# Expert stage of a two-block network: seven weight slabs in the ring, gated sums into the residual, tokens gathered for two experts at once

### What is the reference?

```python
def expert_choice_moe(xn, w_router, w_gate, w_up, w_down):
    cap = EC_CAPACITY_FACTOR * T // N_EXPERTS            # 64
    aff = jax.nn.softmax((xn @ w_router).astype(jnp.float32), axis=-1)
    g, idx = lax.top_k(jnp.swapaxes(aff, 1, 2), cap)
    xs = xn[bidx, idx]
    hid = jax.nn.silu(jnp.einsum('becd,edf->becf', xs, w_gate)) * jnp.einsum('becd,edf->becf', xs, w_up)
    y = jnp.einsum('becf,efd->becd', hid, w_down) * g[..., None].astype(xn.dtype)
    return jnp.zeros_like(xn).at[bidx, idx].add(y)

def second_block(...):
    ...
        x = x + gt1 * mixed
        hf = rms_norm_2(x, g_ffn[l]) * (1 + sc2) + sh2
        x = x + gt2 * expert_choice_moe(hf, w_router[l], w_gate[l], w_up[l], w_down[l])
    return rms_norm_2(x, g_final)
```

### What does the change do?

The ring gets a fourth slot for the whole program. In the expert stage it has seven: the four, two pieces of `region`, and `hT`; their turn follows the order in which they come free, and the router's weights have a tile of their own. The sums of the experts go into the residual `x`, with each expert's output multiplied by the gate row; `moe` is gone. Tokens are gathered as rows for two experts at once (eight matmuls of 512 columns, a copy on ScalarE, eight transposes, the modulation). The last pair's results are spread in two halves of the columns, the first of them between the last two slabs; the final norm's squares are made by halves. The load of the hyena gain is moved behind an event of the second long convolution, and the scratch for descriptors is set to 2048. Left out below: the new layout of the expert stage's tiles, the split of the choice, `pe_turn`, `act_turn`, `gate_halves`, and moved addresses in the hyena stage.

```diff
--- before
+++ after
@@ -31,7 +31,7 @@
 NEG = -1e30
 LAM0 = 0.8 - 0.6 * math.exp(0.0)
 SLAB_N = 512
-N_SLABS = 3
+N_SLABS = 4
 N_BANKS = 8
 BANK = 512
 RPB_ROWS, RPB_COLS = 15, 31
@@ -186,6 +186,8 @@
         self.region = self.tile("region", [P, REGION])
         self.slab_ring.append(self.region[:, REGION - DC * SLAB_N:])
         self.slab_ring.append(self.hT[:, :, :].rearrange("p c n -> p (c n)"))
+        self.slab_ring.append(self.region[:, REGION - 2 * DC * SLAB_N:REGION - DC * SLAB_N])
+        self.slab_ring.append(self.tile("router", [P, DC * N_EXP]))
         self.vecs = self.tile("vecs", [P, DC, 32])
         self.pick = self.tile("pick", [P, 3])
         self.mods = self.tile("mods", [P, 2, 48, 2])
...
@@ -1908,8 +1910,8 @@
     k.ev.same(("slab_read", "dft"), "back_psum", 1, TT_X - 1)
     k.ev.same(("slab_read", "taps"), "taps", 1, TT_X - 1, 1)
     k.ev.same(("slab_read", "first_filter"), "yi", 0, 1)
-    first, second, third = k.slab_turn
-    k.slab_turn = [third, second, first]
+    fourth, first, second, third = k.slab_turn
+    k.slab_turn = [fourth, third, second, first]
 
 
 def sp_claim(sp, k, key):
@@ -2178,7 +2180,8 @@
         if order == 0:
             for c in range(TT_X):
                 pool_taps(pool, k, sb, 1, c)
-            pool.wait_ge(*k.ev("half", "K", 1, 3, 1))
+        else:
+            pool.wait_ge(*k.ev("yi", 1, 1))
             pool.dma_start(sb.gain_row, k.A["hyena_norm_g_2"][0].partition_broadcast(P)).then_inc(
                 *pool.lands("hyena_gain", "hyena_gain"))
     for t in range(TT_X):
@@ -2244,30 +2247,48 @@
...
+GROUPS = [(0,)] + [(e, e + 1) for e in range(1, N_EXP - 1, 2)] + [(N_EXP - 1,)]
+GROUP_OF = {e: (g, i) for g, group in enumerate(GROUPS) for i, e in enumerate(group)}
+...
+def chosen_in(e):
+    return [n for n in ((1, 2) if e == 0 else (e + 2,)) if n < N_EXP]
 ...
+        self.rows = k.cx[:, 0, :]
+        self.xs = [v.rearrange("p (e n) -> p e n", e=2) for v in (k.cx[:, 1, :], k.carve(at[11], 2 * DC * CAP))]
+        self.gate = k.gate_row[:, 0:2 * HALF]
+
+    def tokens(self, e):
+
+        g, i = GROUP_OF[e]
+        return self.xs[g % 2][:, i, :]
 
 
 def sp_experts(sp, k):
-    A = k.A
-    sp_token_weights(sp, k, "router", ("w_router_2", 0), D, [(0, N_EXP)])
-    k.ev.same(("slab_read", "region"), "added", "second_out", 1, TT_X - 1)
+
+    k.ev.same(("slab_read", "region_end"), "yi", 1, 1)
+    k.ev.same(("slab_read", "region"), "gemm", ("second_out", 1, TT_X - 1))
     k.ev.same(("slab_read", "hT"), "gemm", ("router", 0, TT_X - 1))
-    k.holder[N_SLABS], k.holder[N_SLABS + 1] = "region", "hT"
-    k.slab_turn = [N_SLABS] + k.slab_turn[0:2] + [N_SLABS + 1] + k.slab_turn[2:]
+    end, tokens, middle = range(N_SLABS, N_SLABS + 3)
+    k.holder.update({end: "region_end", middle: "region", tokens: "hT"})
+    first, second, third, fourth = k.slab_turn
+    k.slab_turn = [first, end, second, third, fourth, middle, tokens]
     for e in range(N_EXP):
         for s in range(FF_E // SLAB_N):
             sp_slab(sp, k, ("gate", e, s), ("w_gate_2", e), 0, s * SLAB_N, SLAB_N)
@@ -2277,9 +2298,11 @@
                 sp_slab(sp, k, ("down", e, n, ks), ("w_down_2", e), ks * DC * P, n * SLAB_N, SLAB_N)
 
 
-def pe_weights_past(pe, k, key, act_T, slabs):
+def pe_weights_past(pe, k, key, act_T, slabs, between=None):
 
     bank = pe_bank(pe, k, key)
+    if between is not None:
+        k.held_banks = {k.banks[key]}
     for n, slab_key in enumerate(slabs):
         slab = k.slab(slab_key)
         pe.wait_ge(*k.ev("slab", slab_key))
@@ -2289,6 +2312,9 @@
                 mm = pe.matmul(bank[half * CAP:(half + 1) * CAP, 0:HALF], act_T[:, f * CAP:(f + 1) * CAP],
                                slab[:, kc, half * HALF:(half + 1) * HALF], n + kc == 0, n == len(slabs) - 1 and kc == DC - 1)
         mm.then_inc(*pe.done("slab_read", slab_key))
+        if n == 0 and between is not None:
+            between()
+            k.held_banks = set()
     k.ev.same(("past", *key), "slab_read", slabs[-1])
 
 
...
+def pe_gather(pe, k, ex, g):
+
+    n = CAP * len(GROUPS[g])
+    for e in GROUPS[g]:
+        pe.wait_ge(*k.ev("chosen", e))
+    for half in range(2):
+        bank = pe_bank(pe, k, ("rows", g, half))
         for t in range(TT_X):
-            mm = pe.matmul(bank[:, dc * CAP:(dc + 1) * CAP], k.y[:, t, dc * P:(dc + 1) * P],
-                           ex.hot[:, i, t * CAP:(t + 1) * CAP], t == 0, t == TT_X - 1)
-    mm.then_inc(*pe.done("gathered_psum", e))
+            mm = pe.matmul(bank[0:n, :], ex.hot[:, t, 0:n], k.y[:, t, half * 512:(half + 1) * 512], t == 0, t == TT_X - 1)
+        mm.then_inc(*pe.done("rows_psum", g, half))
+
+
+def act_gather(act, k, ex, g):
+    n = CAP * len(GROUPS[g])
+    for half in range(2):
+        act.wait_ge(*k.ev("rows_psum", g, half))
+        if g:
+            act.wait_ge(*k.ev("gathered_psum", g - 1, half))
+        act.activation(ex.rows[0:n, half * 512:(half + 1) * 512], k.bank(("rows", g, half))[0:n, :], ACT.Copy).then_inc(
+            *act.done("rows", g, half))
+        k.ev.same(("freed", ("rows", g, half)), "rows", g, half)
+
+
+def pe_gathered(pe, k, ex, g):
+
+    n = CAP * len(GROUPS[g])
+    for half in range(2):
+        bank = pe_bank(pe, k, ("gather", g, half))
+        pe.wait_ge(*k.ev("rows", g, half))
+        for c in range(4):
+            at = half * 512 + c * P
+            mm = pe.transpose(bank[:, c * n:(c + 1) * n], ex.rows[0:n, at:at + P], k.ident[0:n, 0:n])
+        mm.then_inc(*pe.done("gathered_psum", g, half))
+
+
+def dve_gather(dve, k, ex, g):
+
+    size = len(GROUPS[g])
+    A2, B2 = k.cols("ffn", 8), k.mod2[:, 24:32, 0]
+    if g >= 2:
+        dve.wait_ge(*k.ev("slab_read", ("up", GROUPS[g - 2][-1], FF_E // SLAB_N - 1)))
+    for half in range(2):
+        c = slice(half * 4, half * 4 + 4)
+        x4 = ex.xs[g % 2].rearrange("p e (d r) -> p d e r", r=CAP)[:, c, 0:size, :]
+        rows = k.bank(("gather", g, half))[:, 0:4 * size * CAP].rearrange("p (d e r) -> p d e r", e=size, r=CAP)
+        shape = [P, 4, size, CAP]
+        dve.wait_ge(*k.ev("gathered_psum", g, half))
+        dve.tensor_tensor(x4, rows, A2[:, c].unsqueeze(2).unsqueeze(3).to_broadcast(shape), ALU.mult).then_inc(
+            *dve.done("scaled", g, half))
+        k.ev.same(("freed", ("gather", g, half)), "scaled", g, half)
+        dve.wait_ge(*k.ev("scaled", g, half))
+        dve.tensor_tensor(x4, x4, B2[:, c].unsqueeze(2).unsqueeze(3).to_broadcast(shape), ALU.add).then_inc(
+            *dve.done("gathered", g, half))
+
+
...
+def dve_scatter(dve, k, ex, pair, t, ns=(0, 1)):
     for half in range(2):
-        out = ex.moe[:, t, :].rearrange("p (n h d) -> p n h d", n=2, h=2)[:, :, half, :]
-        rows = k.bank(("scatter", pair, t, half)).rearrange("p (n d) -> p n d", n=2)
-        dve.wait_ge(*k.ev("scattered", pair, t, half))
-        if pair == 0:
-            dve.tensor_copy(out, rows).then_inc(*dve.done("summed", pair, t, half))
-        else:
-            dve.wait_ge(*k.ev("summed", pair - 1, t, half))
-            dve.tensor_tensor(out, out, rows, ALU.add).then_inc(*dve.done("summed", pair, t, half))
-        k.ev.same(("freed", ("scatter", pair, t, half)), "summed", pair, t, half)
+        key = ("scatter", pair, t, half, ns)
+        out = k.x[:, t, :].rearrange("p (n h d) -> p n h d", n=2, h=2)[:, ns[0]:ns[-1] + 1, half, :]
+        rows = k.bank(key).rearrange("p (n d) -> p n d", n=2)[:, ns[0]:ns[-1] + 1, :]
+        dve.wait_ge(*k.ev("scattered", *key[1:]))
+        if pair:
+            dve.wait_ge(*dve.last("summed"))
+        dve.tensor_tensor(out, out, rows, ALU.add).then_inc(*dve.done("summed", *key[1:]))
+        k.ev.same(("freed", key), "summed", *key[1:])
+
+
+def dve_expert_out(dve, k, ex, e, n):
+    dve.wait_ge(*k.ev("past", "down", e, n))
+    dve.wait_ge(*k.ev("row", "second_g2", n))
+    if e >= 4:
+        dve.wait_ge(*k.ev("scattered", e // 2 - 2, TT_X - 1, 1, (0, 1)))
+    s = slice(n * HALF, (n + 1) * HALF)
+    dve.tensor_tensor(ex.ye[:, e % 4, s], k.bank(("down", e, n))[:, 0:HALF], ex.gate[:, s], ALU.mult).then_inc(
+        *dve.done("expert_out", e, n))
+    k.ev.same(("freed", ("down", e, n)), "expert_out", e, n)
 
 
...
     pe_token_gemm(pe, k, "router", D, [(0, N_EXP)], k.hT, TT_X, modulated_chunk(k, "ffn"))
     pe_choose(pe, k, ex, 0)
     pe_gather(pe, k, ex, 0)
+    pe_gathered(pe, k, ex, 0)
+    pe_turn(pe, k, ex, 0)
     for e in range(N_EXP):
-        if e + 1 < N_EXP:
-            pe_choose(pe, k, ex, e + 1)
+        for n in chosen_in(e):
+            pe_choose(pe, k, ex, n)
+        for half in range(2):
+            pe.wait_ge(*k.ev("gathered", GROUP_OF[e][0], half))
         for s in range(N_S):
-            pe.wait_ge(*k.ev("gathered", e))
-            pe_weights_past(pe, k, ("gate", e, s), ex.xs[:, e % 2], [("gate", e, s)])
-            pe_weights_past(pe, k, ("up", e, s), ex.xs[:, e % 2], [("up", e, s)])
```

(153 more changed lines are left out.)

36 lines of the change are left out of this document (20 added, 16 removed).

### What did one profiled run look like?

How to read it: one execution, slowest core, us unless ns; L and a number is a source line. 1 busy time by engine, 2 the same in 40 slices (tenths; PEclk the granted TensorE clock), 3 DMA queues, 4 the chain that set the end, 5 groups by cost and what they waited for, 6 DMA issues and landing times.

```text
span 3794.2 us, 39903 instructions
## 1 busy us (share of the span) xinstructions
PE 3455.7 (91%) x17124; PEld 1999.1 (53%) x17124; DVE 990.9 (26%) x2407; ACT 625.2 (16%) x1401; POOL 164.4 (4%) x190
## 2 busy tenths in 40 slices
PE   7997888999999999788999989967889999999996
PEld 4544655744444445464444445443366666667664
DVE  1325652101010011582100021447532121221212
ACT  1203632101010011362000020231110000000000
POOL 1100000000000010000000010012100000000000
PEclk9998999999999999899999999968989999999998
DMA  8321003653333221111212121101049999999996
GB/s 318 138 118 45 1 4 144 253 222 133 133 137 133 78 100 67 56 35 44 89 67 88 67 77 67 42 1 43 5 200 427 424 423 422 427 423 423 424 426 267
DMA packets 49695, 662.81 MB, mean 175 GB/s; under 512 B 6095, under 2 KB 6634, under 8 KB 9648
## 3 DMA queue, kind: packets, MB, share of 16 engines
q1 hardware_dynamic: 46960, 653.14, 41.9%
q0 software_dynamic: 2560, 7.13, 0.7%
HBM read 658.14 MB, written 2.10 MB: 174 GB/s over the span
## 4 chain that ended last, share of the span: by engine, by line
PE 78%; DVE 9%; DMA 5%; ACT 4%; issue 2%; POOL 1%; SPq 0%; DVEq 0%; POOLq 0%; ACTq 0%
PE psum L129 74%; PE psum L132 4%; ACT region L135 2%; DMA slab<-in_w_up 2%; DVE stats L151 2%; DVE region L138 1%; ACT junk L135 1%; DMA hT<-in_w_up 1%; POOL stats L138 1%; ACT y L135 1%; DVE y L148 1%; DMA slab<-in_w_mod 1%; DVE region L148 1%; DVE cx L138 1%; DMA slab<-in_w_down 1%
## 5 line engine op out<-in xcount | busy, mean ns | idle before, releaser
L129 PE MATMUL psum<-slab,region 128*64 128x256 f32 (+1 forms) x5024 | 998.2, 438 | 20.1 <-ACT region L135 7.2
L129 PEld LDWEIGHTS psum<-slab,region 128*64 128x64 f32 (+1 forms) x5024 | 519.0, 151 | 471.8 <-issue 330.7
L129 PE MATMUL psum<-hT,slab 128*128 128x512 f32 (+1 forms) x1956 | 752.1, 545 | 8.5 <-DVE hT L138 8.5
L129 PEld LDWEIGHTS psum<-hT,slab 128*128 128x128 f32 x1956 | 374.6, 193 | 366.0 <-issue 339.4
L129 PE MATMUL psum<-slab,hT 128*128 128x512 f32 (+2 forms) x1472 | 566.3, 541 | 0.6 <-DVE hT L145 0.6
L135 ACT ACTIVATE region<-psum 128x512 f32<-128x512 f32 (+2 forms) x440 | 175.8, 424 | 1767.4 <-PE psum L129 1355.5
L129 PE MATMUL psum<-region 128*64 128x256 f32 (+6 forms) x2628 | 379.9, 396 | 79.6 <-ACT region L135 68.2
L129 PEld LDWEIGHTS psum<-slab,hT 128*128 128x128 f32 x1472 | 271.3, 195 | 267.5 <-issue 262.7
L129 PEld LDWEIGHTS psum<-region 128*64 128x64 f32 (+3 forms) x2628 | 257.8, 169 | 182.1 <-ACT region L135 78.8
L138 DVE TENSOR_TENSOR region<-region 128x512 f32<-128x512 f32 (+7 forms) x187 | 91.4, 507 | 513.7 <-ACT region L135 512.0
L132 PE MATMUL psum<-ident,region 128*128 128x128 f32 x1176 | 189.6, 295 | 30.8 <-DVE region L148 10.4
(11 more groups left out here) (204 smaller groups left out, 1683.3 us busy)
## 6 DMA issues: line engine op xcount, KB each, us to landing
slab<-in_w_gate SPq DMA_DIRECT2D x39, 2048.0 KB, 16.1
slab<-in_w_up SPq DMA_DIRECT2D x38, 2048.0 KB, 14.8
slab<-in_w_down SPq DMA_DIRECT2D x38, 2048.0 KB, 20.0
slab<-in_w_mod SPq DMA_DIRECT2D x24, 2048.0 KB, 7.8
slab<-in_w_mlp_in SPq DMA_DIRECT2D x24, 2048.0 KB, 9.6
slab<-in_w_mlp_out SPq DMA_DIRECT2D x24, 2048.0 KB, 10.1
slab<-in_w_in SPq DMA_DIRECT2D x21, 2048.0 KB, 8.2
region<-in_w_gate SPq DMA_DIRECT2D x13, 2048.0 KB, 15.6
```

The lines of the kernel that those rows point to most:

```text
L129: return self.real.matmul(out, lhsT, rhs, start=start, stop=stop) if self.real else Dry()
```

### How long did it take before?

| what | value |
| --- | --- |
| time, median of 3 (lowest to highest) | 3795.03 us (3792.95 to 3796.13) |
| the profiled execution: its time, its span | 3796.12 us, 3794.2 us |
| mean granted TensorE clock, share of full speed | 0.956 |
| PE busy | 3455.7 us, 91% of the span |
| DVE, ACT, POOL busy | 26%, 16%, 4% |
| HBM read | 658.14 MB, 174 GB/s over the span |
| chain that ended last | PE 78%, DVE 9%, DMA 5%, ACT 4%, issue 2% |

### Did it help?

New time over old: 0.9924, so faster.

| what | before | after |
| --- | --- | --- |
| time, median | 3794.27 us (4 runs) | 3765.61 us (4 runs, 3763.95 to 3767.14) |
| ratio, 95% interval | | 0.9924 [0.9907, 0.9941] |
| span of the profiled execution | 3794.2 us | 3762.0 us |
| mean granted TensorE clock | 0.956 | 0.959 |
| PE busy | 3455.7 us | 3414.0 us |

What follows compares the result with a forecast made beforehand. Transfers were taken to bound the expert stage. Ring slots net of expert 0's later start -8, tail -11, program's start -4 and later gain load +1 sum to -22 us, giving 3773 us, range 3762 to 3784.

Steps and rivals of the forecast that it cites:

- The bound: Expert stage: gapless DMA at 423 GB/s, 4.96 us a slab, sets the time; it ends when the last slab lands, plus a tail.
- the two main terms: Expert stage: seven ring slots instead of five, net -8 us with expert 0's later start; shorter work after the last slab, -11.
- the term of the program's start: Program's start: a fourth slot lets the fourth modulation slab, awaited 10.88 us by TensorE, be issued at once; about -4 us.
- that of expert 0's start: Expert 0's gather, 13.91 us before, gets a copy and transposes behind it; TensorE starts perhaps 2 us later.
- the tail: Last slab's landing to the end: 37.6 us become 26, each tile taking about 3 us instead of 7; -11 us.
- The slots: Expert stage: seven slots instead of five let two more slabs land before TensorE's first expert; 9.9 us less to stream.
- The rival that the deeper ring also streams faster: Five-slot follow-up's rival: seven slots also stream at 427 against 424 GB/s, 8 us more over 185 slabs; no chance given.
- the wait for the later hyena gain: Hyena stage: loading the gain later may cost 1 us.
- Gathers off the path: Expert stage: faster gathers, like sums in the residual and fewer copies, lie off the path since transfers bound it; no gain priced.

### Why was the prediction right, and where its terms were off?

The prediction was 3773 us (3762 to 3784) and the time is 3765.6 us: the direction and the range hold, the gain was forecast at 22 us and is 28.7 (32.2 in the profiled spans).

The main cause of the outcome is the shorter end of the kernel behind the last weight slab. With five slots in the ring, putting the old end back (sums apart, gate and residual over the four tiles at the end) made the stretch from the first refill of the ring to the end 15.9 us longer, 951.3 to 967.2 us, half of the change's gain. The second is the two more slots: taking them away alone cost 10.2 us (941.1 to 951.3). The third is an earlier first read of a slab, 4.9 us. With 1.2 us that no run took apart these make the 32.2.

The bound and the two main terms were right as mechanisms. That the sum came so near is in part luck: the term of the program's start left nothing at the experts, that of expert 0's start had the wrong sign, and the tail gave more than was forecast.

- **The bound.** The claim was that transfers bound the expert stage and that its end is the last slab plus a tail. That holds: 917 to 928 us for 185 or 187 slabs, 4.96 us a slab, with seven slots and with five.
- **The slots.** Two slabs fewer to stream were priced at 9.9 us; taking the slots away cost 10.2. The rival that the deeper ring also streams faster was suggested by the mean rate, 427 against 423 GB/s, and is wrong here: with seven slots half of the engines' time ended ten microseconds before the last slab was complete. The Trainium skill's page DMA: Bandwidth & Descriptors says, under why a DMA increments its semaphore by 16, that the engines of one transfer finish independently and that only the full count means that all has landed. The DMA share of about 0.5 from 3728 to 3738 us agrees with it.
- **The tail, mis-sized.** From the last landing to the end 37.6 us were to become 26, 11 us less; they became 22.7, which is 14.9 less, and putting the old end back made them 38.0 again. Each tile was priced at about 3 us instead of 7, and that is right (2.92 us from one last multiplication to the next, 3749.71 to 3752.63, against 7.03). The three steps from the first tile's last multiplication to the fourth's took 7.9 us instead of 21.1, which is most of the gain; the work ahead of them took 10.4 instead of 12.1, and the rest to the end 4.4 in both. The prediction did not say how its 26 us were made up. Half of the gain was credited to the wrong part: with the last scatter in one piece the stretch to the end is only 0.8 us longer, since the first half of the scatter, put between the last two slabs, made TensorE read the last one 2.7 us after its landing. So the gain does not come from the halves. What is left of the new end is gate and residual out of the tiles (two steps of 1.24 us in each) and squares for which VectorE no longer waits between its own steps; no run took these two apart.
- **The start of expert 0, wrong in sign.** The step that failed is that the copy and the transposes behind the new gather make TensorE start about 2 us later, with the gather itself taken at its old length. The copy and transposes cost about 1.1 us, but the gather got 4.1 us shorter, and the first refill came 4.9 us earlier. The old gather ran wholly at a granted clock of 0.50, which is 1.2 GHz, and so took 13.91 us; in the new one the clock rose to 1.00, 2.4 GHz, 4.3 us before its end, and it took 9.83 us. With the low clock throughout the new gather would have taken about 14 us too (an estimate: the 4.3 us at the higher clock taken twice). With the old form for expert 0 alone the gather took 13.92 us and the refill came 3.8 us later. About 1.0 of the other 1.1 us is the choice on VectorE ahead of the gather, which started 9.6 us behind the router's read instead of 10.6. The Trainium skill's page TensorE: Matmul & The Clock Gate says, under the HAM clock gate, that the array's clock is halved when it was idle and full when it was busy. Here the trace does not agree, as far as the busy time of its records goes: TensorE was busy all the time from 2810 to 2820 us in the old form, and the granted clock stayed at 0.50.
- **The fourth slot at the program's start, nothing left of it at the experts.** It was priced at 4 us, since TensorE waited 10.88 us for the fourth modulation slab. That step failed: issued 15 us earlier, the slab landed 0.2 us earlier (29.91 instead of 30.12 us), with the transfer engines busy all the time in both kernels (DMA share 0.92 or more from 5 to 30 us). The modulation was ready 3.1 us earlier all the same, but 2.9 of them come from products that ran at a granted clock of 1.00 instead of 0.50, and the product behind them lost 1.7 again. The router was read at 2795.25 us instead of 2795.21. On the way there the wait for the later hyena gain took about 1.2 us, as priced (its load landed 8.68 us after its issue point, beside a slab load, against 3.4 us before), and the output product behind it, part of it at the lower clock, 1.1 us more (56.41 against 55.29 us). Traces of kernels with the change differ by almost 4 us at this point, so a balance of one or two microseconds is not shown. The Trainium skill's page DMA: Bandwidth & Descriptors says, on queues, rings and completion order, that an engine takes turns between the queues that have work for it; the two loads at once agree with that.
- **Gathers off the path, nearly.** The claim was that a faster gather lies off the path. With 55 us of matmuls put back in pieces of 13.6 us the stretch to the end grew by 8.4 us, 6.0 of them in one gap while the ring was full in the first experts; with 51 us in pieces of 3.4 us it grew by 4.3 us, 2.6 of them there. So more than nine tenths of the small pieces, and more than four fifths of the large ones, cost nothing, but the slack was not free of limits: TensorE's waits fell from 55.6 to about 15 us in both. The 1.2 us that remain between the kernel before and the one with five slots and the old end lie ahead of the last landing (930.9 against 929.2 us), not in the tail. Faster gathers may be their cause; no run shows it.

### What carries over to other kernels?

Where a stream of weights is the bound, count slabs: what is gained is the transfers that can be done before the stream's first reader starts, the time at which that reader starts, and the work behind the last slab. Move what is linear (a gate, a residual) into work that hides under the stream, and be wary of putting work between the last two slabs: here it delayed the last read by about as much as it saved. Before counting on an earlier issue of a load, look at the DMA share of that time: here a slab issued 15 us earlier, with the engines busy throughout, landed 0.2 us earlier. Before pricing a short product behind an idle stretch, look at the granted clock in its rows; here the product's form decided at which of the two levels it ran.

### What did the runs show of the hardware that was not expected?

- Matmuls of 64 columns with weights of 128 columns left the granted clock at 0.50 through 13.9 us without an idle moment, while matmuls of 512 columns at the same place brought it to 1.00 within 9.8 us.
- A mean rate can rise without a transfer ending earlier: 427 GB/s with seven slots, 423 to 427 with five, and 4.96 us a slab for the last engines in both. The surplus shows as a half-busy end of the stream, ten microseconds with seven slots and two or three with five.
- The load of 256 KB took 3.4 us from issue to landing alone and 8.7 us beside a load of 2048 KB on another queue.
